# Query weights earlier in the load queue, and rotary halves swapped by shuffles: a hybrid linear and differential attention layer on 8 cores

### What is the reference?

```python
def rotate_pairs(v, cos, sin):
    v1, v2 = jnp.split(v, 2, axis=-1)            # 16 + 16 channels
    return jnp.concatenate([v1 * cos - v2 * sin, v1 * sin + v2 * cos], axis=-1)

def apply_axial_rope(x, tables):
    cos_r, sin_r, cos_c, sin_c = tables
    xr, xc = jnp.split(x, 2, axis=-1)            # 32 + 32 channels
    return jnp.concatenate([rotate_pairs(xr, cos_r, sin_r), rotate_pairs(xc, cos_c, sin_c)], axis=-1)
...
        h = rmsnorm(xs, norm_gain[l]) * (1.0 + sc[:, None, :]) + sh[:, None, :]
        gq, gk, gv, g_f, g_b, dq, dk, dv, gate = project(h, w_in[l], w_gla_alpha[l], b_gla_alpha[l])
        o_gla, _, _ = gla_bidirectional(gq, gk, gv, g_f, g_b, state_gla_fwd[:, l], state_gla_bwd[:, l])
        dq = apply_axial_rope(dq, rope_tables)
        dk = apply_axial_rope(dk, rope_tables)
        k_all = jnp.concatenate([cache_diff_k[:, l], dk], axis=1)
        v_all = jnp.concatenate([cache_diff_v[:, l], dv], axis=1)
        o_diff = diff_attention(dq, k_all, v_all, lam)
        xs = xs + gt[:, None, :] * merge_heads(o_gla, o_diff, gate, ...)
```

### Which lines change?

Four things change. GpSimd's queue issues the query weights right behind x's block 3, ahead of the small tables. SyncE's queue waits for x's last block, loads the rotary tables first, then `dlam` and `hg`, and `s0` only behind the key weights. The sign-matrix product and ScalarE's cast go: VectorE swaps the halves with a `stream_shuffle` from PSUM (lane XOR 16 in each group of 32), and the sign sits in the sine table. The order list is rearranged around this, and the small lambda and gain arithmetic moves from the last normalisation block to the gate items.

```diff
@@ order (core of it) @@
-        ("ab", 7), ("gv", 2), ("gv", 3), ("st", 3), ("rs", 3), ("gv", 4), ("gv", 5), ("xn", 3), ("h", 3, 2), ("lr", 3), ("gv", 6), ("gv", 7),
-        ("gv", 8), ("dq", 0), ("ab", 8), ("ab", 9), ("tr", 5), ("rx", "q", 0, 1), ("ab", 10), ("gv", 9), ("gv", 10), ("ab", 11), ("gv", 11),
-        ("rr", "q", 0, 1), ("lr", 4), ("lr", 5), ("gz", 6), ("dq", 1), ("gz", 7), ("gz", 8), ("rx", "q", 1, 1), ("gz", 0), ("dq", 2),
+        ("gv", 2), ("gv", 3), ("ab", 7), ("st", 3), ("gv", 4), ("rs", 3), ("xn", 3), ("h", 3, 2), ("lr", 3), ("gv", 5), ("gv", 6), ("gv", 7),
+        ("gv", 8), ("dq", 0), ("ab", 8), ("ab", 9), ("ab", 10), ("tr", 5), ("gv", 9), ("ab", 11), ("gv", 10), ("gv", 11), ("rx", "q", 0, 1),
+        ("lr", 4), ("rr", "q", 0, 1), ("lr", 5), ("dq", 1), ("gz", 6), ("gz", 7), ("gz", 8), ("rx", "q", 1, 1), ("dq", 2), ("rx", "q", 2, 1),
...
@@ TensorE @@
-                elif k == "rr":
-                    P.wait_ge(sem("d_const"), 32)
...
-                    P.wait_ge(sem("rxA"), n)
-                    mm(psb(it)[:, 0:nt], constb[:, C_R:C_R + 128], rx[(n - 1) % 4][:, 0:nt], True, True).then_inc(MM[it][0], 1)
...
@@ ScalarE @@
-                elif k == "rx":
...
-                    a.copy(out=rx[(n - 1) % 4][:, 0:nt], in_=psb(src, ri)[:, 0:nt]).then_inc(sem("rxA"), 1)
@@ VectorE @@
                 elif k == "rx":
...
-                    V.wait_ge(sem("d_rope"), 32)
-                    V.wait_ge(sem("rxA"), n)
+                    src = ("d" + kind, h)
+                    V.wait_ge(*MM[src])
+
+                    h_done(V, 2)
                     if n > 2:
                         V.wait_ge(sem("ropeadd"), n - 2)
-                    v.tensor_tensor(out=rt1[(n - 1) % 2][:, 0:nt], in0=psb(("d" + kind, h), ri)[:, 0:nt], in1=rcos[:, c0:c0 + nt],
+                    v.stream_shuffle(out=rt2[(n - 1) % 2][:, 0:nt], in_=psb(src, ri)[:, 0:nt], mask=[lane ^ 16 for lane in range(32)]).then_inc(sem("swap"), 1)
+                    V.wait_ge(sem("d_rope"), 32)
+                    v.tensor_tensor(out=rt1[(n - 1) % 2][:, 0:nt], in0=psb(src, ri)[:, 0:nt], in1=rcos[:, c0:c0 + nt],
                                     op=ALU.mult).then_inc(EV[it][0], 1)
                 elif k == "rr":
...
-                    v.tensor_tensor(out=rt2[(n - 1) % 2][:, 0:nt], in0=psb(it)[:, 0:nt], in1=rsin[:, c0:c0 + nt], op=ALU.mult).then_inc(EV[it][0], 1)
+                    V.wait_ge(sem("swap"), n)
+                    rot = rt2[(n - 1) % 2][:, 0:nt]
+                    v.tensor_tensor(out=rot, in0=rot, in1=rsin[:, c0:c0 + nt], op=ALU.mult).then_inc(EV[it][0], 1)
@@ GpSimd's queue @@
             load_x(p, 3, 0)
             load_x(p, 3, 1)
+            load_weights(1)
             p.dma_start(out=wal, in_=wal_d).then_inc(sem("d_wal"), 16)
             p.dma_start(out=walo, in_=walo_d).then_inc(sem("d_wal"), 16)
             p.dma_start(out=constb[:, 0:C_ID], in_=const_d[:, 0:C_ID]).then_inc(sem("d_const"), 16)
-            p.dma_start(out=constb[:, C_R:], in_=const_d[:, C_R:]).then_inc(sem("d_const"), 16)
+            p.dma_start(out=constb[:, C_ONES16:], in_=const_d[:, C_ONES16:]).then_inc(sem("d_const"), 16)
             p.dma_start(out=maskb, in_=mask_d).then_inc(sem("d_maskb"), 16)
-            load_weights(1)
             load_weights(2)
@@ SyncE's queue @@
-            S_.wait_ge(sem("d_w0"), 16)
-            q.dma_start(out=hg, ...).then_inc(sem("d_hg"), 16)
-            q.dma_start(out=dlam, ...).then_inc(sem("d_dlam"), 16)
             h_done(S_, 2)
-            q.dma_start(out=s0, ...).then_inc(sem("d_s0"), 16)
+            S_.wait_ge(sem("d_x31"), 16)
             q.dma_start(out=rcos, in_=cos_d).then_inc(sem("d_rope"), 16)
             q.dma_start(out=rsin, in_=sin_d).then_inc(sem("d_rope"), 16)
+            q.dma_start(out=dlam, ...).then_inc(sem("d_dlam"), 16)
+            q.dma_start(out=hg, ...).then_inc(sem("d_hg"), 16)
+            S_.wait_ge(sem("d_w2"), 16)
+            q.dma_start(out=s0, ...).then_inc(sem("d_s0"), 16)
@@ sine table @@
-        sin[p] = np.sin(ang)
+        sin[p] = np.sin(ang) if d % 32 >= 16 else -np.sin(ang)
```

More of the change, by code:

```diff
@@ L23 @@
 SCALE_ATT = 0.125
-C_LF01, C_LB01, C_LF16, C_LB16, C_MSF16, C_MSB16, C_ID, C_R, C_ONES, C_ONES16 = [i * 128 for i in range(10)]
-C_TM = 10 * 128
-NCONST = 10 * 128 + 4
+C_LF01, C_LB01, C_LF16, C_LB16, C_MSF16, C_MSB16, C_ID, C_ONES16 = [i * 128 for i in range(8)]
+C_TM = 8 * 128
+NCONST = 8 * 128 + 4
 M_DIR, M_DIR16, M_LR, M_SAME = 0, 6, 12, 16
@@ L130 @@
 SPARE = (20, 8, 5)
-NBANKS = {"wu": 1, "st": 1, "gr": 1, "md": 1, "gq": 1, "ab": 1, "tr": 1, "lr": 1, "gv": 1, "dq": 2, "rr": 1, "dk": 2, "dp": 1,
+NBANKS = {"wu": 1, "st": 1, "gr": 1, "md": 1, "gq": 1, "ab": 1, "tr": 1, "lr": 1, "gv": 1, "dq": 2, "dk": 2, "dp": 1,
           "dv": 1, "G": 1, "gz": 1, "gw": 1, "gc": 1, "gd": 1, "od": 1, "gA": 2, "oA": 2, "ga": 2, "go": 2, "ot": 1, "qk": 2, "av": 2, "op": 2, "oq": 2}
@@ L373, in build_program @@
         rsin = t.take([128, 1024], F32)
-        rx = [t.take([128, 512], BF16) for _ in range(4)]
         rt1 = [t.take([128, 512], F32) for _ in range(2)]
@@ L451, in build_program @@
         JOBS = [it for it in ORDER if it[0] == "qk"]
-        RX = [it for it in ORDER if it[0] == "rx"]
         POSTS = [it[1:] for it in ORDER if it[0] == "hs"]
@@ L482, in gla_buffers_free @@
             e.wait_ge(sem("ropeadd"), 12)
-            e.wait_ge(*MM[last("rr")])
         def first_weights_done(e):
@@ L598, in pe @@
                     fm(it, wb, it[1] * 128, {"dq": OWN, "dk": SAMPLE, "dp": PROMPTS}[k])
-                elif k == "rr":
-                    P.wait_ge(sem("d_const"), 32)
-                    _, kind, h, ri = it
-                    n = NTH[("rx",) + it[1:]]
-                    nt = 256 if kind == "q" else 512
-                    P.wait_ge(sem("rxA"), n)
-                    mm(psb(it)[:, 0:nt], constb[:, C_R:C_R + 128], rx[(n - 1) % 4][:, 0:nt], True, True).then_inc(MM[it][0], 1)
                 elif k == "gz":
@@ L621, in pe @@
                     u = it[1]
+                    P.wait_ge(sem("d_const"), 32)
                     if u < 6:
@@ L828, in act @@
                                      scale=aT[:, kc, ii:ii + 1]).then_inc(sem("hA"), 1)
-                    if b == 3:
-                        A.wait_ge(sem("lam2"), 2)
-                        a.activation(out=lam2e, in_=lam2, func=AF.Exp).then_inc(sem("lam2e"), 1)
                 elif k == "gq" and mine:
@@ L891, in act @@
                     a.activation(out=l_tm[u], in_=e_tm[n % 2], func=AF.Ln, bias=1.0, scale=1.0).then_inc(sem("l"), 1)
+                    if u == 2:
+                        A.wait_ge(sem("lam2"), 2)
+                        a.activation(out=lam2e, in_=lam2, func=AF.Exp).then_inc(sem("lam2e"), 1)
                 elif k == "gw":
@@ L1041, in dve @@
                                             scalar1=mask[32:34, M_LR + g_:M_LR + g_ + 1], scalar2=None, op0=ALU.mult).then_inc(sem("lrTo"), 1)
[L1042 to L1058, removed]
-                        V.wait_ge(sem("nlam"), 1)
-                        for T in range(NTILE):
-                            v.memset(dv1[T][:, :, 128:130], 1.0).then_inc(sem("dv1s"), 1)
                 elif k == "gq" and mine:
@@ L1096, in dve @@
                     v.tensor_copy(out=dqT[h][:, 0:512], in_=psb(it, 0)).then_inc(sem("dqp"), 1)
+                elif it == ("gz", 1):
+                    V.wait_ge(sem("d_dlam"), 16)
+                    for i in range(2):
+                        c = V.step(v.tensor_tensor(out=lscr, in0=dlam[:, 2 * i * 64:(2 * i + 1) * 64],
+                                                   in1=dlam[:, (2 * i + 1) * 64:(2 * i + 2) * 64], op=ALU.mult))
+                        V.wait_ge(V.own, c)
+                        v.tensor_reduce(out=lam2[:, i:i + 1], in_=lscr, axis=AX.X, op=ALU.add).then_inc(sem("lam2"), 1)
+                        V.wait_ge(sem("lam2"), i + 1)
+                elif it == ("gz", 3):
+                    V.wait_ge(sem("lam2e"), 1)
+                    c = V.step(v.tensor_tensor(out=nlam, in0=lam2e[:, 1:2], in1=lam2e[:, 0:1], op=ALU.subtract))
+                    V.wait_ge(V.own, c)
+                    v.tensor_scalar(out=nlam, in0=nlam, scalar1=-LAM_INIT, scalar2=None, op0=ALU.add).then_inc(sem("nlam"), 1)
+                    V.wait_ge(sem("d_hg"), 16)
+                    v.tensor_scalar(out=hg[:, 0, :], in0=hg[:, 0, :], scalar1=0.5, scalar2=None, op0=ALU.mult)
+                    v.tensor_scalar(out=hg[:, 1, :], in0=hg[:, 1, :], scalar1=0.5 * (1.0 - LAM_INIT), scalar2=None, op0=ALU.mult).then_inc(sem("hg"), 1)
+                    V.wait_ge(sem("lam2"), 2)
+                    V.wait_ge(sem("nlam"), 1)
+                    for T in range(NTILE):
+                        v.memset(dv1[T][:, :, 128:130], 1.0).then_inc(sem("dv1s"), 1)
                 elif k == "rx":
@@ L1112, in dve @@
                     c0 = 512 * ri if kind == "k" else 0
-                    if n > 2:
```

(23 more changed lines are left out.)

### Where does the old version spend its time?

One profiled execution on the slowest core, in us unless ns is written; L12 is line 12 of the kernel. 1 busy time (PEld: TensorE's weight loads), 2 busy tenths in 40 slices (PEclk: granted clock), 3 DMA queues, 4 the chain that ended last, 5 costly groups with the idle time before them and its releaser, 6 DMA issues.

```text
span 264.7 us, 5127 instructions; the slowest of 8 cores (255.8 to 264.7 us)
## 1 busy us (share of the span) xinstructions
PE 214.6 (81%) x1646; PEld 115.0 (43%) x1646; DVE 161.1 (61%) x331; ACT 136.2 (51%) x235; POOL 89.3 (34%) x112
## 2 busy tenths in 40 slices
PE   0034398599995999999989999999998999997950
PEld 0013154274541565545435445455544455654410
DVE  0013623649458132466479895978578888877685
ACT  0063202657655024646638454673668687878322
POOL 7960000000000006223354597797354334225000
PEclk9999999889999599999999999999999999999795
DMA  6999999999999300991110585989999932136304
GB/s 145 228 163 161 151 159 239 249 200 279 119 260 144 57 2 3 156 162 43 40 42 0 112 130 96 217 169 204 235 162 156 156 83 83 66 119 232 144 0 160
DMA packets 25530, 36.56 MB, mean 138 GB/s; under 512 B 3933, under 2 KB 18464, under 8 KB 25504
## 3 DMA queue, kind: packets, MB, share of 16 engines
q0 software_dynamic: 19104, 21.52, 51.6%
q1 hardware_dynamic: 5872, 13.66, 17.3%
q10 hardware_dynamic: 528, 1.05, 1.4%
HBM read 47.26 MB, written 5.77 MB: 200 GB/s over the span
## 4 chain that ended last, share of the span: by engine, by line
PE 59%; DMA 16%; DVE 9%; issue 6%; POOL 5%; ACT 3%; another core or an unknown queue 1%; DVEq 0%; ACTq 0%; POOLq 0%
PE psb L508 55%; DMA arena<-wab 16%; PE psb L769 3%; DVE arena L1000 2%; POOL arena L1303 1%; DVE arena L1232 1%; ACT arena L827 1%; DVE arena L1249 1%; POOL arena L1373 1%; POOL arena L1371 1%; DVE arena L1285 1%; DVE arena L1263 1%; PE psb L718 1%; POOL arena L1356 1%
## 5 line engine op out<-in xcount | busy, mean ns | idle before, releaser
L508 PE MATMUL psb<-arena 128*128 128x512 bf16 (+8 forms) x1310 | 196.8, 309 | 39.6 <-ACT arena L811 17.8
L508 PEld LDWEIGHTS psb<-arena 128*128 128x128 bf16 (+3 forms) x1310 | 96.6, 100 | 133.7 <-issue 66.9
L956 ACT ACTIVATE arena<-psb 128x1024 bf16<-128x1024 f32 x32 | 31.4, 1021 | 6.5 <-PE psb L508 6.4
L1336 POOL MEMSET arena<- 128x1024 bf16 x3 | 2.7, 951 | 84.3 <-PE psb L508 84.3
L827 ACT ACTIVATE arena<-arena 128x256 bf16<-128x256 f32 (+1 forms) x21 | 12.8, 681 | 20.2 <-DVE arena L1023 18.8
L1000 DVE TENSOR_TENSOR arena<-arena 128x512 f32<-128x512 f32 (+1 forms) x32 | 15.3, 551 | 11.5 <-ACT arena L820 11.5
L769 PE MATMUL psb<-arena 128*128 128x129 bf16 x256 | 18.5, 223 | 1.3 <-ACT arena L956 1.3
L1363 POOL TENSOR_TENSOR arena<-arena 128x512 f32<-128x512 f32 x12 | 15.8, 1328 | 11.1 <-DVE arena L1129 11.1
L1347 POOL TENSOR_TENSOR arena<-arena 128x512 bf16<-128x512 f32 (+1 forms) x12 | 13.2, 1110 | 18.4 <-DVE arena L1115 18.3
L769 PEld LDWEIGHTS psb<-arena 128*128 128x128 bf16 x256 | 15.3, 99 | 5.6 <-issue 4.0
L1106 DVE TENSOR_TENSOR arena<-psb,arena 128x512 f32<-128x512 f32 (+1 forms) x12 | 7.1, 600 | 12.0 <-ACT arena L861 11.5
(11 more groups left out here) (112 smaller groups left out, 241.1 us busy)
## 6 DMA issues: line engine op xcount, KB each, us to landing
arena<-wmod POOLq DMA_DIRECT2D x6, 1024.0 KB, 20.3
arena<-win POOLq DMA_DIRECT2D x6, 1024.0 KB, 30.3
arena<-xtm SPq DMA_DIRECT2D x6, 512.0 KB, 4.4
arena<-xT POOLq DMA_DIRECT2D x4, 512.0 KB, 41.0
arena<-xT POOLq DMA_DIRECT2D x2, 1024.0 KB, 53.8
arena<-wout POOLq DMA_DIRECT2D x2, 1024.0 KB, 9.5
yp<-arena SPq DMA_DIRECT2D x4, 512.0 KB, 4.0
arena<-wab POOLq DMA_DIRECT2D x2, 544.0 KB, 34.3
```

Of the source, the lines that this page charges most:

```text
L508: return nc.tensor.matmul(out, lhsT=lhsT, rhs=rhs, start=start, stop=stop)
L956: a.activation(out=E[n % 4], in_=psb2(it), func=AF.Exp, scale=SCALE_ATT).then_inc(EV[it][0], 1)
```

### How long did it take before?

| what | value |
|---|---|
| median of 3 runs | 266.07 us (264.94, 266.07, 289.47) |
| profiled execution | 265.84 us, span of its slowest core, 7: 264.7 us |
| spans of cores 0 to 7 | 256.9, 258.5, 263.9, 257.7, 255.8, 259.3, 257.1, 264.7 us |
| busy on core 7 | PE 214.6, DVE 161.1, ACT 136.2, POOL 89.3 us |
| chain that ended last | PE 59%, DMA 16%, DVE 9%, issue 6% |

### What was predicted before the run?

The prediction took TensorE on the slowest core as the limit: 264.7 - 3.0 - 2.4 - 2.4 = 256.9 us of span, plus 1.1 from span to time, giving 258.0 us, 8 in 10 between 254.8 and 261.5.

### What happened to the run time?

Run time went down by 1.3%.

The changed kernel takes 263.18 us (median of 7 runs) where the kernel before takes 267.51 (median of 7, run beside it). The ratio is 0.987, 95% interval 0.983 to 0.992: 1.3% faster, where 3% was forecast. The predicted range ended at 261.5 us.

What follows compares the result with a forecast made beforehand.

Steps and rivals of the forecast that it cites:

- The hole (the wait for the query weights) and its clock: TensorE on core 7 waits 3.0 us for query weights, then loses 2.4 us at low clock; earlier loading recovers both.
- The tables' late arrival: Small tables queued behind the query weights on GpSimd's queue land later, but are first used near 102 us.
- The twelve sign-matrix products: Shuffles remove these rotary products from saturated TensorE: 2.7 us in all, of which 2.4 us are counted as saved.
- off the path: VectorE's twelve added rotary shuffles, some 7 us, were said to cost no time because windows show it busy 56%.
- the strongest way to miss: Shuffles read PSUM slowly, say 1.5 us each; TensorE waits through the rotary stretch, all gain is lost, ending at 267 us.
- The floor of 258.0 us: Core 5, which has no wait for query weights, gives the same forecast time: 259.3 - 2.4 + 1.1 us.

### Why was the prediction wrong?

The changed kernel took 263.18 us beside 267.51, and the main cause of the gain is the load order. With the query weights moved in front of the tables alone the kernel took 261.13 us beside 264.69, ratio 0.990; with the whole change but the tables in front again it took 264.61, ratio 1.000. With the tables in front a core can find its query weights missing at the end of the value projection, wait about 3 us, and then run the first query tile at the low one of TensorE's two clock levels, 1.2 GHz (granted clock 0.51 between 86 and 92 us on the slowest core before). The time is that of the slowest core, so one such core of eight is enough; the profile before had two. The forecast of 258.0 us was missed for two reasons: the swap by shuffles, counted as 2.4 us saved, saved nothing, and without the hole the slowest core is still slower than the fast ones.

**The hole (the wait for the query weights) and its clock, 3.0 + 2.4 us: right.** Before, the slowest core cast its first query tile at 91.64 us, against 84.8 to 86.3 us on the six cores without a long wait. After the change the slowest core is there at 86.72, 4.9 us earlier, with the clock at 1.00. No core waits more than 1.2 us for the weights.

**The tables' late arrival, said to hold up nothing: right.** A 17 KB table takes 66.6 us from issue to landing instead of 56.5, and TensorE does not wait for it.

**The twelve sign-matrix products, 2.4 us off a saturated TensorE: saved, and more than given back.** On cores without a load wait, the thirteenth exponential of the attention scores, with the same items of the order list in front of it in every variant, comes 117.83 us behind the first query cast in the kernel before and 115.56 us with the shuffles left out altogether. That is 2.3 us less, with the new order of work in it too. With the shuffles in it is 118.95 us: they cost 3.4 us, and with each shuffle done twice the mark moves on to 128.31 us. The step that failed is the one that put the shuffles on VectorE at no cost, because the windows show it busy 56% there: "off the path". Three things were wrong with it.

- The 56% was the mean of 110 to 130 us on core 7, a core delayed by its hole. On core 3, which had no hole, VectorE was busy 25.57 of the 36 us between 106 and 142 us, 71%. Adding most of 7.6 us of shuffles to that gives about 90%. After the change it is 34.17 of 36 us, on core 5. The three rows:

```profile
110.00:130.00 20.00, 20.00 (x118) 10.01 (x116) 11.17 (x19) 11.30 (x22) 8.04 (x8) 1.00 0.53 91
106.00:142.00 36.00, 34.61 (x238) 17.36 (x237) 25.57 (x39) 20.06 (x39) 16.35 (x14) 1.00 0.28 55
106.00:142.00 36.00, 32.32 (x231) 16.80 (x230) 34.17 (x72) 16.80 (x33) 18.40 (x15) 1.00 0.51 92
```

- The shuffle stands in front of the multiply that frees the PSUM banks of a key tile. It took 726 ns for 512 columns, above the 600 assumed; TensorE then waited 2.4 us in two pieces for that multiply, and without the shuffles this wait is gone. The Trainium skill, in "VectorE: DVE Perf Modes", section "The perf-mode tier table (the rule you actually need)", says that the shuffle has only the slowest of VectorE's modes, whatever its operands. The trace agrees: 726 ns, beside 671 for the fp32 multiply from PSUM.
- VectorE's other work grew too. The nine multiplies of keys by decays went from 845 to 1274 ns on average, 3.9 us in all; without the shuffles but with the new order of work they are still at 1162. The small lambda and gain arithmetic, 2.4 us, now falls into this stage as well. So the rearranged list has its share in the load on VectorE.

The mechanism that the prediction named as the strongest way to miss, banks held by the shuffle while TensorE waits, is the one that happened, at half the supposed size: 0.73 us a shuffle and not 1.5. It took back the 2.4 us and, together with the new order, about 1.1 us more (117.83 against 118.95 us). Of the new order of work, the later loads on SyncE's queue and the moved arithmetic, none was run alone, so their shares stay open.

**The floor of 258.0 us, from one core without a hole: wrong.** It took the third slowest core of one execution, and again 2.4 us of saved products, for what the slowest of all would need. Without holes the cores still ended between 256.8 and 262.0 us in the profiled run, and the slowest core at 261.2 to 262.4 us in each of the six runs behind the ratio. In the profile after, the slowest core casts its first query tile 2.1 us later than a fast one (86.72 against 84.63 us) and needs 1.2 us more from there to the last exponential, with a wait of 1.7 us for the gate weights near 205 us on the way. Behind it, it needs 1.7 us more: its last output products take 7.55 us against 6.32, at a granted clock of 0.83 against 1.00. That is 5.0 us together, the 262.0 against 257.0 us of the spans.

None of the eight cores before had that wait for the gate weights. It shows on 2 cores after (1.7 and 0.2 us), on 2 with the weights moved alone (1.1 and 0.3), on 3 without the shuffles (1.4, 0.8 and 0.7) and on 1 with each shuffle done twice (0.3): always with the weights in front, and on none with the tables in front. Whether earlier cores now collide in their loads is open; no run took it apart.

The sum, redone for the slowest core's span: 264.7 - 4.9 (hole and clock) + 2.2 = 262.0, plus the 1.2 us between this span and its time, 263.2. The 2.2 us are what it needs more behind the first query cast, 175.3 us where the slowest core before needed 173.1. The saved products are in it and do not show; 1.7 us of it is the size of the wait for the gate weights.

### What carries over to other kernels?

On several cores the time is a maximum: look for the wait that only the slowest cores have, but do not take the fastest cores, or one execution, for what remains once it is gone. A few small loads in front of a large one on the same queue are worth moving behind it when their consumers come later, and that can be one line. Before work is shifted from a full engine to a half idle one, add it to that engine's busy time in exactly the stretch where it lands, on a core that no load delays, and count it as on the path if it sits in front of what frees a bank. To compare two orders of work, take a mark that has the same work in front of it in both.

### What did the runs show of the hardware?

VectorE and GpSimd are slower in elementwise work from SBUF when they overlap. Two decay multiplies that begin while GpSimd adds the rotary halves take 3.43 us, and the same multiply takes 0.68 us a little later, alone. Five of the nine take about 1.75 us on core 5 after, each beside such an addition; before, one did, on core 3. Core 5 after, in order of time, VectorE and then GpSimd (start us, us, instruction):

```profile
112.24 3.43 DVE L1122 TENSOR_TENSOR arena<-arena 128x512 bf16<-128x512 f32 x2
116.82 0.68 DVE L1122 TENSOR_TENSOR arena<-arena 128x512 bf16<-128x512 f32 x1
118.63 0.68 DVE L1122 TENSOR_TENSOR arena<-arena 128x512 bf16<-128x512 f32 x1
```

```profile
111.92 3.19 POOL L1332 TENSOR_TENSOR arena<-arena 128x512 bf16<-128x512 f32 x2 [3.51 <-DVE arena L1100]
```

The Trainium skill, in "SBUF — State Buffer", section "🔬 SBUF: two separate sides", says that GpSimd and a VectorE operation with two SBUF inputs share a pair of ports as an exclusive lock, and that the later one waits. The rows fit this: from the start of the first addition to the end of the second multiply 3.75 us pass, and two additions at 1.27 us (GpSimd's time for one before, beside VectorE's work from PSUM) and two multiplies at 0.68 us one after another would make 3.9, an estimate from rows. No run took the overlap away, so it is read from the rows and not tested.

The clock that a wait of TensorE costs differs from run to run. Between 82 and 95 us the granted clock was 0.74 on the two cores before (longest waits 3.0 and 4.5 us), but 0.87 on the three cores that waited 2.8 to 3.2 us with the tables in front and the shuffles kept. The wait of 1.9 us for the gate near 150 us left the clock at 1.00 on core 5 after (150 to 154 us) and went with 0.76 on core 4 and 0.82 on core 6. These two cores reach the ninth exponential 113.4 and 113.5 us behind the first cast, core 5 at 111.8.
